# Output matrices of both layer attentions as three rounded products, weights and gathered heads in two parts

### What is the reference?

```python
for i in range(DEPTH):                                   # 2 layers
    h = rmsnorm_2(x, norm_mix[i])
    na_q, na_k, na_v, q_lat, kv_lat, k_rope, gate_a, gate_b = split(h @ w_in[i])
    y_a = neighbourhood_attention(na_q, na_k, na_v, na_rpb[i]) @ w_na_o[i]   # 8 heads of 64 -> 512x1024
    y_b = latent_attention(q_lat, kv_lat, k_rope, ...) @ w_mla_o[i]          # 8 heads of 64 -> 512x1024
    merged = sigmoid(gate_a) * y_a + sigmoid(gate_b) * y_b
    x = x + merged @ w_out[i]
    x = x + expert_choice_moe(rmsnorm_2(x, norm_moe[i]), ...)    # 16 experts, 201 MB of weights a layer
    ...
```

### What was edited?

The weights of `ya` and `yb` become split units like the others, the gathered heads get a high and a low part, and each of the eight tasks becomes 24 products on float32r words in place of 8 on float32 words. New plan entries `("heads", name, from, to)` make the two parts of chunks of `naT` and `mlT`: ACT copies the high part, rounded, to the space of the bias tiles or of `uT`, and DVE subtracts it in place. Four of them serve `yb` one chunk each, one serves all of `ya`. In the changed tasks the four chunks are the outer loop, and each waits for its own `heads` entry only. Since four units now take two slots, the layer's ring has 248 slots in place of 244.

```diff
 SPLIT = {..., "naq", "nak", "nav", "lat", "ga", "gb", "ya", "yb", "pg", "out"}
...
+LAYER_PLAN.remove(("split", "yb", 1))
+LAYER_PLAN.insert(LAYER_PLAN.index(("split", "out", 2, 0)), ("split", "yb", 1))
+put_behind(LAYER_PLAN, ("QT", 3), ("heads", "ya", 0, 4))
+for _c in range(3):
+    put_behind(LAYER_PLAN, ("S", NAH + 2 * _c + 4) if _c < 2 else ("T", NAH + 7), ("heads", "yb", _c, _c + 1))
+put_behind(LAYER_PLAN, ("V", NAH + 7), ("heads", "yb", 3, 4))
...
                 elif name in ("ya", "yb"):
-                    src = naT if name == "ya" else mlT
...
-                    ins = feat(bank, 256, src, 4, wv=U.at(P, 4, 512)[:, :, (i % 2) * 256:(i % 2 + 1) * 256])
+                    for k in range(4):
+                        if i == 0:
+                            pe.wait_ge(heads_parts, heads_at(l, name, k) + 1)
+                        for c in range(2):
+                            w_ = slice(c * P, (c + 1) * P)
+                            for term, (wv, xv) in enumerate(((hi, xh), (hi, xl), (lo, xh))):
+                                ins = U.mark(mm(bank[:, c * T:(c + 1) * T], wv[:, k, w_], xv[:, k, :],
+                                                start=k == c == term == 0, stop=k == 3 and term == 2,
+                                                skip_group_check=True))
...
+                    elif what == "heads":                                    # ACT
+                        for c in range(*entry[2:]):
+                            act.wait_ge(pv_read, att_at(l, 2 * c + 1 + NAH * (h == "yb")) + 1)
+                        ins = A(heads_hi[h][:, T * entry[2]:T * entry[3]], heads_all[h][:, T * entry[2]:T * entry[3]], ACT.Copy)
...
+                    elif what == "heads":                                    # DVE
+                        dve.wait_ge(heads_high, heads_at(l, h, entry[3] - 1) + 1)
+                        V.tensor_tensor(heads_lo[h][:, w_], heads_all[h][:, w_], heads_hi[h][:, w_].bitcast(F32),
+                                        ALU.subtract).then_inc(heads_parts, entry[3] - entry[2])
```

More of the change, by code:

```diff
@@ L253 @@
 SPLIT = {"e_xq", "e_gate", "e_rq", "e_rk", "e_rv", "e_za", "o_xq", "o_gate", "o_q", "o_kc", "o_vc", "o_ks", "o_vs",
-         "o_kw", "o_vw", "o_gl", "naq", "nak", "nav", "lat", "ga", "gb", "pg", "out"}
+         "o_kw", "o_vw", "o_gl", "naq", "nak", "nav", "lat", "ga", "gb", "ya", "yb", "pg", "out"}
 def units_of(entry):
@@ L335, in with_splits @@
         unit = unit_of(plan[k])
-        if unit[0] in SPLIT and unit not in HEADS + EARLY:
+        if unit[0] in SPLIT and unit not in HEADS + EARLY and ("split", *unit) not in sum(put.values(), []):
             high = at[unit] + 1
@@ L377, with put_behind @@
 LAYER_PLAN = _first + [e for e in LAYER_PLAN if e not in _first]
+def put_behind(plan, mark, entry):
+    plan.insert(plan.index(mark) + 1, entry)
+LAYER_PLAN.remove(("split", "yb", 1))
[4 more added lines that the diff above has]
+put_behind(LAYER_PLAN, ("V", NAH + 7), ("heads", "yb", 3, 4))
 LAST = 4
@@ L519, in build @@
         mlv = view(na_at + 1024, P, TT, 512)
-        naT = view(take(1024), P, 4, T)
+        heads_hi = {"ya": big_r[:, F_at:F_at + 4 * T], "yb": big_r[:, uT_at:uT_at + 4 * T]}
+        naT_at = take(1024)
+        naT = view(naT_at, P, 4, T)
+        heads_all = {"ya": big[:, naT_at:naT_at + 4 * T], "yb": big[:, na_at:na_at + 4 * T]}
+        heads_lo = {"ya": big_r[:, naT_at:naT_at + 4 * T], "yb": big_r[:, na_at:na_at + 4 * T]}
         krr, krb = view(take(64), P, TT, MLR), view(take(64), P, TT, MLR)
@@ L600, in build @@
         x_ple = sem("x_embedded")
+        heads_high, heads_parts = sem("heads_high"), sem("heads_parts")
         y_out, stored = sem("y_out"), sem("stored")
@@ L686, in out_at, with heads_at @@
             return j if l is None else 2 + l
+        def heads_at(l, name, c):
+            return 8 * l + 4 * (name == "yb") + c
         def layer_gains(l):
@@ L794, in _ @@
                     elif name in ("ya", "yb"):
-                        tall_l(a["w_na_o_2"] if name == "ya" else a["w_mla_o_2"], l, 512, 512 * i, 512)
+                        tall_l(a["w_na_o_2"] if name == "ya" else a["w_mla_o_2"], l, 512, 512 * i, 512, split=True)
                     else:
@@ L1003, in project @@
                 if i % SHARE.get(name, 1) == 0:
-                    unit[0] = Unit(l, (name, i) if name in SPLIT else None)
+                    unit[0] = Unit(l, (name, i // SHARE.get(name, 1)) if name in SPLIT else None)
                 if not isinstance(n, int) or n > 1:
@@ L1044, in project @@
                 elif name in ("ya", "yb"):
-                    src = naT if name == "ya" else mlT
[L1046 to L1049, removed]
-                    ins = feat(bank, 256, src, 4, wv=U.at(P, 4, 512)[:, :, (i % 2) * 256:(i % 2 + 1) * 256])
+                    cols = slice((i % 2) * 256, (i % 2 + 1) * 256)
+                    lo, hi = (slot_words(s_, 4 * 512, ring_r).rearrange("p (a b) -> p a b", a=4)[:, :, cols]
+                              for s_ in (U.slot, U.high))
+                    xh, xl = (h_[name].rearrange("p (k t) -> p k t", k=4) for h_ in (heads_hi, heads_lo))
+                    for k in range(4):
[7 more added lines that the diff above has]
+                                                skip_group_check=True))
                 elif name == "pw":
@@ L1916, in _ @@
                         copy_pT(h, att_at(l, h), b_pT)
+                    elif what == "heads":
+                        for c in range(*entry[2:]):
+                            act.wait_ge(pv_read, att_at(l, 2 * c + 1 + NAH * (h == "yb")) + 1)
+                        ins = A(heads_hi[h][:, T * entry[2]:T * entry[3]], heads_all[h][:, T * entry[2]:T * entry[3]], ACT.Copy)
+                        ins.then_inc(heads_high, entry[3] - entry[2])
                     elif what == "QT":
@@ L2334, in _ @@
                         done(dve, V.tensor_copy(dst, banks[7][r, (h % 2) * T:(h % 2 + 1) * T]), pv_read, i + 1)
+                    elif what == "heads":
+                        w_ = slice(T * entry[2], T * entry[3])
+                        dve.wait_ge(heads_high, heads_at(l, h, entry[3] - 1) + 1)
+                        V.tensor_tensor(heads_lo[h][:, w_], heads_all[h][:, w_], heads_hi[h][:, w_].bitcast(F32),
+                                        ALU.subtract).then_inc(heads_parts, entry[3] - entry[2])
                     elif what == "latent":
```

### Where does the old version spend its time?

The page is one execution under the profiler, slowest core; times in us unless marked ns, Lnnn a source line. Parts: engine busy times, 40 slices in busy tenths (PEclk is TensorE's granted clock), DMA queues, the critical chain, the costliest instruction groups (busy, mean ns, idle before and its releaser), DMA issues.

```text
span 1915.1 us, 29488 instructions
## 1 busy us (share of the span) xinstructions
PE 1555.7 (81%) x12502; PEld 1136.4 (59%) x12502; DVE 611.6 (32%) x915; ACT 498.9 (26%) x910; POOL 194.7 (10%) x214
## 2 busy tenths in 40 slices
PE   7999999999999998675765756999998665666656
PEld 6999899898798876232322324997874222323225
DVE  3556534667555452000000003655340000000005
ACT  3534233456443432000000003454330000000003
POOL 0042000011041100000000003311100000000003
PEclk9999999999999999888788788999999888888889
DMA  9564749333554369999999999654389999999994
GB/s 294 164 207 164 230 151 303 121 102 111 180 168 152 138 234 377 426 426 426 425 427 424 428 426 345 194 157 155 127 348 399 426 426 424 428 425 427 426 425 140
DMA packets 166894, 563.65 MB, mean 294 GB/s; under 512 B 10559, under 2 KB 120027, under 8 KB 133896
## 3 DMA queue, kind: packets, MB, share of 16 engines
q1 hardware_dynamic: 159012, 552.08, 74.5%
q10 hardware_dynamic: 7780, 10.10, 1.6%
HBM read 561.08 MB, written 5.23 MB: 296 GB/s over the span
## 4 chain that ended last, share of the span: by engine, by line
PE 53%; DMA 37%; DVE 3%; issue 2%; ACT 2%; POOL 1%; SPq 0%; DVEq 0%; ACTq 0%; POOLq 0%
DMA ring<-in_moe_w 35%; PE bank L956 27%; PE bank L1198 6%; PE bank L1576 4%; PE bank L915 4%; DMA ring<-in_ple_gate_w 2%; PE bank L1597 2%; PE bank L1260 1%; PE bank L1079 1%; ACT big L1694 1%; PE bank L1459 1%; PE bank L1128 1%; PE bank L1028 1%; PE bank L1269 1%; PE bank L1164 1%
## 5 line engine op out<-in xcount | busy, mean ns | idle before, releaser
L1576 PE MATMUL bank<-ring,big 128*32 128x256 f32 x3840 | 282.2, 445 | 184.9 <-DMA ring<-in_moe_w 184.1
L956 PE MATMUL bank<-big_r,ring_r 128*128 128x256 f32 (+1 forms) x2760 | 343.3, 285 | 0.0
L1576 PEld LDWEIGHTS bank<-ring,big 128*32 128x32 f32 x3840 | 147.3, 124 | 324.7 <-issue 283.2
L956 PEld LDWEIGHTS bank<-big_r,ring_r 128*128 128x128 f32 (+1 forms) x2760 | 334.6, 191 | 3.0 <-issue 2.2
L2039 DVE TENSOR_TENSOR ring_r<-ring,ring_r 128x2048 fp32r<-128x2048 f32 (+2 forms) x105 | 244.6, 2333 | 142.0 <-ACT ring_r L1647 140.5
L1694 ACT ACTIVATE big<-bank 128x512 f32<-128x512 f32 (+2 forms) x186 | 87.6, 491 | 568.4 <-PE bank L915 360.6
L1647 ACT ACTIVATE ring_r<-ring 128x2048 fp32r<-128x2048 f32 (+2 forms) x109 | 204.5, 1881 | 12.0 <-DMA ring<-in_ev_w_out 4.9
L1597 PE MATMUL bank<-ring,big 128*32 128x512 f32 x1024 | 140.0, 650 | 73.7 <-DMA ring<-in_moe_w 55.4
L2425 DVE SCALAR_TENSOR_TENSOR big<-big,bank 128x256 f32<-128x256 f32 x32 | 13.5, 421 | 458.2 <-ACT big L1943 458.2
L1198 PE MATMUL bank<-ring_r,big_r 128*128 128x512 f32 x576 | 136.5, 395 | 2.0 <-DVE big_r L2046 2.0
L915 PE MATMUL bank<-big 128*128 128x128 f32 (+4 forms) x632 | 101.7, 288 | 41.9 <-ACT big L1694 24.2
(11 more groups left out here) (202 smaller groups left out, 1405.5 us busy)
## 6 DMA issues: line engine op xcount, KB each, us to landing
ring<-in_moe_w SPq DMA_DIRECT2D x120, 2048.0 KB, 23.7
ring<-in_moe_w SPq DMA_DIRECT2D x128, 1024.0 KB, 25.0
ring<-in_w_in SPq DMA_DIRECT2D x28, 1024.0 KB, 5.3
ring<-in_od_w_in SPq DMA_DIRECT2D x22, 1024.0 KB, 6.4
ring<-in_ev_w_in SPq DMA_DIRECT2D x20, 1024.0 KB, 6.8
big<-in_moe_w SPq DMA_DIRECT2D x8, 2048.0 KB, 11.1
ring<-in_ev_w_out SPq DMA_DIRECT2D x8, 1024.0 KB, 4.8
ring<-in_od_cmp_w SPq DMA_DIRECT2D x8, 1024.0 KB, 8.3
```

The costliest lines, as they stand in the source:

```text
L956: ins = unit[0].mark(mm(dst, lhsT, rhs, start=start and n == 0, stop=stop and n == len(terms) - 1))
L1576: ins = mm(banks[5 + up][32 * j:32 * j + 32, 0:256], xg[:, k, q, :], wv[:, r, 256 * j:256 * (j + 1)], start=k == 0, stop=k == KC - 1)
```

### How fast was the old version?

| | us |
|---|---|
| median of 3 runs (lowest, highest) | 1920.02 (1919.53, 1924.21) |
| the profiled execution | 1916.94 |
| its span, first to last instruction | 1915.1 |
| PE busy in it | 1555.7 (81%) |
| DVE busy | 611.6 (32%) |
| ACT busy | 498.9 (26%) |
| POOL busy | 194.7 (10%) |

### What happened to the run time?

About level: a run takes 0.30% more time than it did.

| | before | after |
|---|---|---|
| median of 20 runs each (lowest, highest), us | 1920.99 (1916.32, 1925.54) | 1926.62 (1923.06, 1933.19) |
| ratio after / before, 95% interval | | 1.0030 (1.0022 to 1.0038) |
| span of the profiled execution, us | 1915.1 | 1925.2 |
| mean granted clock of PE | 0.934 | 0.932 |

A forecast was written before the change was run, and what follows sets the result against it. The chain of waits bounds the kernel: PE in the latent attention, PE and DVE nearly level in the tail, DVE ending last. A delay of 2.35 us a layer, 4.7 for two, on 1920.02 gave 1924.7 us; range 1917.0 to 1930.0.

The forecast's parts named there:

- The late maxima: Latent attention: splits ahead of the maxima make S 13 2.4 late, S 15 2.7 late and T 15 1.25 us late.
- the signs of being wrong: PE idle under 1.5 us before T 15, third output tile under 20 us behind V 15, experts' stage length changed.
- The subtraction of heads: On DVE, no more than 0.69 us; but for the one of `ya`, it runs beneath ACT's next split.
- PE's saving in `ya`: Tasks of `ya` on PE: 1.84 us a layer saved, all gone because T 15 is late.
- The term of 0.46 a task: PE's projections: 24 rounded products take 3.05 us where a task took 3.51; 7.4 us for 16 tasks.
- The tail: From V 15 to third merged block: 20.2 us becomes 21.15, waits of 3.65 go, ACT and DVE work comes; 2.35 late.
- The loads: Two spare loads go out some 5 us later, costed at nothing; without cover the experts wait up to 5 us.
- The clock: PE's gap ahead of T 15: the forecast had no fall of the clock, as PE is dense before it.
- The rival: Clock falls in PE's gap of some 3 us ahead of T 15, 1.4 us reach V 15's copies; chance 0.29.
- the rival with both layers: Clock falls ahead of T 15 in both layers: 1927.5 us; one layer gives 1926.1; chance 0.29 from the first on.

The follow-up runs named there:

- the filled gap: Changed kernel with eight more float32 products on constants, result unread, put ahead of T 15 on PE: 1927.13 us, ratio to before 1.0034.
- `yb` alone: Changed kernel with only the `yb` matrix made of three rounded products, `ya` staying float32: 1924.39 us, ratio to before 1.0017.
- `ya` alone: Changed kernel with only the `ya` matrix made of three rounded products, `yb` staying float32: 1914.57 us, ratio to before 0.9967.
- the best version: Changed kernel with the attention's plan rearranged, heads and splits put where DVE and ACT have free time: 1906.36 us, ratio to before 0.9930.
- the tail's split moved: Changed kernel with splits of `ya` 0, `ya` 1, `yb` 0 put earlier and that of `yb` 1 behind V 11: 1917.68 us, ratio to before 0.9991.
- The control: Kernel before, float32 products kept, with three of the four splits of `out` moved: 1918.69 us, ratio to before 0.9990.

### Why was the prediction right, and where it was off?

- **The late maxima: right.** None of the signs of being wrong came: PE idles for 3.46 us ahead of T 15, the third output tile begins 22 us behind the end of V 15, and the experts' stage keeps its length. S 13 predicted at 666.7, measured 666.58 on the clock of before (671.40 - 4.82); S 15 predicted 677.7, measured 677.48; T 15 predicted 681.05, measured 680.87. With the clock kept up by the filled gap, the whole delay was 2.33 and 2.32 us a layer; predicted 2.35. It is that close because two small errors cancel: T 15 came 0.2 us earlier than reckoned, the tail added 0.1 more. The subtraction of heads, put at no more than 0.69, took 1.26 behind S 12 and S 14; it ran beneath ACT's split, as reckoned, so this changed nothing.
- **PE's saving in `ya`: mis-sized, and without effect.** The term of 0.46 a task, from the products' length, should have been 0.62, from start to next start. It made the gap 3.46 us where the text had "some 3"; it did not change the sum, as the prediction's claim that T 15 eats all of it holds: alone, the same saving shortens the stretch by 2.54.
- **The tail: right.** From the start of V 14 to the third tile it is 23.66 us with `yb` alone (688.14 to 711.80) and 22.44 with the old tail (680.93 to 703.37, `ya` alone): 1.22 more, where the terms had 0.15 and 0.95. DVE's waits there did go, with two new ones on ACT of 0.55 and 1.30.
- **The loads: right in price.** They came later than reckoned and cost nothing; the experts' stage kept its length within 0.5 us.
- **The clock: the step that failed.** The forecast held the clock up, because PE is dense before the gap here. In the profiled execution it fell in both layers all the same. The rival's mechanism took place; its price was 1.07 and 0.69 us, not 1.4: in layer 0, T 15, `pT` and V 14 took 1.77 us more (1.97 and 1.97 where the filled gap has 1.09 and 1.08), of which 1.07 arrived. So the trace reads as the forecast's 4.7 plus 1.8 of the rival. The Trainium skill ("TensorE: Matmul & The Clock Gate", Part 1), by which an idle stretch brings the clock back to half, agrees with 0.50 behind 3.46 us; being dense before did not protect it. The shorter gap of the last section, 2.71 us, bears the rule out in 12 layers of 18 only. How often it falls in the executions that weren't profiled, no run shows.

The measured 1926.62 lies between the forecast, 1924.7, and the rival with both layers, 1927.5. Of the 1.9 us over the forecast, 0.97 is the base: the median of three runs, 1920.02, lay under that of twenty, 1920.99. The change itself cost 5.6 us where the forecast had 4.7 and the trace shows 6.4. That the total shows no more of the clock is luck. It is 0.29% over before by the medians, but the interval of the ratio, 0.22% to 0.38%, lies on both sides of 0.3%: that the case came out as "within 0.3%" was decided by the noise.

### What carries over to other kernels?

Work that is added to an idle engine is free only if nothing urgent stands behind it in that engine's queue: here the same instructions gave 1926.6 or 1906.4 us, depending on where they stand. When a faster product sits ahead of a wait on another engine, its gain turns into idle time, and an idle stretch may cost a second time through the clock; so first find idle time for the work that feeds the product. A gain of 2 us in a kernel of 1900 is read from two fixed points in the trace, where the total can at most confirm it.

### What did the runs show that was not expected?

**A subtraction of 128x256 took 1.26 us beside POOL.** In the changed kernel the one at 666.74 began just behind the probabilities of S 12 on POOL and ended 0.28 us after them, and four of the eight meet POOL in this way (1.11 to 1.26 us); with POOL idle, as at 691.10, it takes 0.43. POOL's row, the group of the eight subtractions in the changed kernel, and that in the best version, where none meets POOL:

```profile
666.68 1.04 POOL L2554 TENSOR_TENSOR big<-big 128x512 f32<-128x512 f32 x1 [6.38 <-DVE big L2174]
```

```profile
L2370 DVE TENSOR_TENSOR big_r<-big,big_r 128x256 fp32r<-128x256 f32 x8 | 6.6, 825 | 4.8 <-ACT big_r L1947 4.4
```

```profile
L2374 DVE TENSOR_TENSOR big_r<-big,big_r 128x256 fp32r<-128x256 f32 x8 | 3.2, 424 | 1.7 <-ACT big_r L1951 1.7
```

The Trainium skill ("SBUF — State Buffer", SBUF: two separate sides) says that a DVE operation with two SBUF inputs and a GpSimd operation exclude one another for a whole instruction; 825 ns against 424 on average agrees. Here it cost nothing, as DVE then waited for ACT anyway, 0.48 us.

**The same gap, two clocks.** Ahead of S 8, unchanged by the edit, PE idles for 2.71 us. Behind it, 8 transpositions took 1.13 us before and 1.94 in the changed kernel:

```profile
634.28 1.13 PE L915 MATMUL bank<-big 128*96 128x128 f32 x8 [2.71 <-ACT big L1694]
...
637.62 1.94 PE L935 MATMUL bank<-big 128*96 128x128 f32 x8 [2.71 <-ACT big L1721]
```

The 8 products of S behind them took 1.89 and 2.61. It made 1.5 of the 4.82 us by which the two profiled executions differ at `gb` 3. The gap stands in both layers of all nine traces here and is 2.70 or 2.71 us long each time; behind it the transpositions took 1.13 us in 6 layers and 1.62 to 1.95 in 12, and both occur in one execution (the changed kernel has 1.13 in layer 1). So the length of a gap alone does not tell whether the clock falls, and some 1.5 us a layer hang on it here. Ahead of T 15 it fell in both layers behind 3.46 and 3.45 us, and with the tail's split moved, behind 1.87 and 1.90 us too (T 15 still at full clock, V 14 at half); behind 0.69 us, with `yb` alone, it did not.

**A wait costs more than its idle time.** The control took away a wait shown as 0.61 us and gained 1.05: the idle time counts from the end of the product before it, and products that follow one another without a wait overlap in these ends. The rows agree: before, the products ahead of the wait and behind it are rows of 5.92 and 11.39 us, 17.31 together, and in the control all of them are one row of 16.86, 0.45 less. These 0.45 and the 0.61 make up the 1.05. What the engine does in the overlap was not tried.
